# Copies back to token order issued by two engines instead of one, casts of two tiles on ScalarE, and a tile-by-tile wait

## What was changed

Of the 16 small copies of each lot, SyncE issues those of token phases 0 and 1, GpSimd those of 2 and 3. Everything that waited for a lot waits for both parts. On GpSimd the first half's copies stand ahead of the reload of the residual and the second half's behind it. ScalarE casts all eight channel blocks of tiles 1 and 2 of the first normalisation, instead of every second one. TensorE's wait for the three normalised tiles ahead of each half of the second mixer becomes three waits, each ahead of the first product that reads the tile.

```diff
     def cast_by_act(it, c):
-        return it.i == 0 and it.t < 3 and c % 2 == 1
+        return it.i == 0 and it.t < 3 and (it.t > 0 or c % 2 == 1)
...
                 pe.wait_ge(*at("zb_act", it.key, it.nch - 1))
-                pe.wait_ge(*at("zb", it.key, it.nch - 2))
+                if not cast_by_act(it, it.nch - 2):
+                    pe.wait_ge(*at("zb", it.key, it.nch - 2))
...
                 for x, (a, b) in enumerate(itiles):
+                    if j == 0:
+                        pe.wait_ge(*at("hb", ("main", 1, 3 * h + x), 7))
...
-            for x in range(3):
-                pe.wait_ge(*at("hb", ("main", 1, 3 * h + x), 7))
...
                             act.wait_ge(*at(f"back0{g // 8}", "all"))
+                            act.wait_ge(*at(f"back_pool0{g // 8}", "all"))
...
             dve.wait_ge(*at(f"back{h}{j // 2}", "all"))
+            dve.wait_ge(*at(f"back_pool{h}{j // 2}", "all"))
...
+        def back_dma(h):
+            for jp in range(2):
+                pool.wait_ge(*at("cat4", h, 8 * jp + 7))
+                if h == 0 and jp == 0:
+                    pool.wait_ge(*at("pmix", *MIXES[-1]))
+                for f in (2, 3):
+                    for i in range(4):
+                        pool.dma_start(out=back[32 * i:32 * i + 32, h, 2 * jp:2 * jp + 2, f, :],
+                                       in_=cat4[32 * f:32 * f + 32, 8 * jp + i:8 * jp + 8:4, :]) \
+                            .then_inc(*done(f"back_pool{h}{jp}", "all" if (f, i) == (3, 3) else (f, i), by=16))
+
         def m0_out():
+            back_dma(0)
             pool.wait_ge(*at("conv", 1, 15))
             pool.wait_ge(*at("back01", "all"))
+            pool.wait_ge(*at("back_pool01", "all"))
             for t in range(3, NT):
                 pool.dma_start(out=hr[:, :, t * TT:(t + 1) * TT], in_=xT[:, :, t * TT:(t + 1) * TT]).then_inc(*done(f"xr{t}", by=16))
+            back_dma(1)
             for j in range(2):
                 pool.wait_ge(*at("back10", "all"))
+                pool.wait_ge(*at("back_pool10", "all"))
                 pool.tensor_copy(out=cat[:, j, HT:T].rearrange("p (m f) -> p f m", f=4), in_=back[:, 1, j]).then_inc(*done("nat_pool", 1, j))
...
                 sp.wait_ge(*at("cat4", h, 8 * jp + 7))
-                for f in range(4):
+                for f in range(2):
                     for i in range(4):
...
-                            .then_inc(*done(f"back{h}{jp}", "all" if (f, i) == (3, 3) else (f, i), by=16))
+                            .then_inc(*done(f"back{h}{jp}", "all" if (f, i) == (1, 3) else (f, i), by=16))
```

## The program it belongs to

```python
def mixer_ab(x, ...):                                     # layer 0
    h = x @ w_in + b_in
    a_val, a_gate, u_b = jnp.split(h, [D_A, 2 * D_A], axis=-1)
    a = a_val * jax.nn.sigmoid(a_gate)
    a = dwconv(a, conv_w, conv_b)                         # width 31
    a = jax.nn.silu(layer_norm(a, n_g, n_b))              # 512 channels
    p = multiscale_pool(u_b.reshape(bsz, length, N_POOL, POOL_C))
    p = jnp.einsum("blgc,gcd->blgd", p, pool_w).reshape(bsz, length, D_B) * pool_scale
    return jnp.concatenate([a, p], axis=-1) @ w_out + b_out

def mixer_c(x, ...):                                      # layer 1
    bg, cg, v = jnp.split(x @ w_in + b_in, 3, axis=-1)
    return (bg * dwconv(cg * v, conv_w, conv_b)) @ w_out + b_out

for i in range(DEPTH):                                    # DEPTH = 2
    m = mixer_ab(h, ...) if i % 2 == 0 else mixer_c(h, ...)
    h = layer_norm(DEEPNORM_ALPHA * h + m, ...)
    h = layer_norm(DEEPNORM_ALPHA * h + conv_glu(h, ...), ...)
```

## Where the time went without the edit

| engine | busy us | share of the span |
|---|---|---|
| TensorE (PE) | 1384.7 | 94% |
| VectorE (DVE) | 956.1 | 65% |
| ScalarE (ACT) | 781.1 | 53% |
| GpSimd (POOL) | 164.1 | 11% |

### One profiled run, no edit

How to read it: one execution, slowest core, us unless ns; L and a number is a source line. 1 busy time by engine, 2 the same in 40 slices (tenths; PEclk the granted TensorE clock), 3 DMA queues, 4 the chain that set the end, 5 groups by cost and what they waited for, 6 DMA issues and landing times.

```text
span 1473.7 us, 25459 instructions; the slowest of 8 cores (1466.9 to 1473.7 us)
## 1 busy us (share of the span) xinstructions
PE 1384.7 (94%) x9666; PEld 934.5 (63%) x9666; DVE 956.1 (65%) x1607; ACT 781.1 (53%) x1378; POOL 164.1 (11%) x284
## 2 busy tenths in 40 slices
PE   4999579999999999999899999999999999999996
PEld 2667346666666666666566666666666666666676
DVE  4555568687832587862378768758876237979656
ACT  1445565877720577850155345338786008676345
POOL 2000111111100111110001110111111001121100
PEclk9999899999999999999999999999999999999998
DMA  9464233744445344445424543534445454575423
GB/s 139 54 118 143 70 104 49 117 82 72 72 68 79 50 78 78 74 78 79 73 44 65 79 72 58 79 66 80 78 72 86 71 88 75 95 129 106 80 47 78
DMA packets 76964, 118.88 MB, mean 81 GB/s; under 512 B 5520, under 2 KB 40128, under 8 KB 76848
## 3 DMA queue, kind: packets, MB, share of 16 engines
q0 software_dynamic: 59696, 99.82, 42.7%
q1 hardware_dynamic: 17152, 17.44, 5.0%
HBM read 200.21 MB, written 8.39 MB: 142 GB/s over the span
## 4 chain that ended last, share of the span: by engine, by line
PE 72%; DVE 14%; ACT 5%; issue 4%; SPq 3%; DMA 2%; POOL 0%; DVEq 0%; ACTq 0%; POOLq 0%
PE ps L431 50%; PE ps L648 15%; DVE hr L1101 3%; SPq L1592 3%; PE ps L688 2%; DVE hr L1104 2%; DMA hb<-xT 2%; PE ps L554 1%; PE ps L494 1%; DVE arena L1325 1%; DVE cb L1336 1%; DVE cb L1398 1%; DVE arena L1391 1%; ACT cb L972 1%; DVE arena L1408 1%
## 5 line engine op out<-in xcount | busy, mean ns | idle before, releaser
L431 PE MATMUL ps<-hb,ringA 128*128 128x344 bf16 (+9 forms) x5952 | 878.7, 310 | 45.0 <-DMA hb<-xT 21.1
L431 PEld LDWEIGHTS ps<-hb,ringA 128*128 128x128 bf16 x5952 | 584.1, 98 | 334.7 <-issue 50.8
L781 ACT ACTIVATE hb<-hr,PT 128x344 bf16<-128x344 f32 (+6 forms) x144 | 96.4, 672 | 289.8 <-DVE hr L1104 289.7
L648 PE MATMUL ps<-arena,ringB 128*128 128x344 bf16 (+5 forms) x1584 | 231.5, 307 | 1.4 <-DVE hr L1349 0.9
L911 ACT ACTIVATE gb<-ps,PT 128x344 bf16<-128x344 f32 (+5 forms) x264 | 144.4, 547 | 165.9 <-PE ps L431 157.3
L648 PEld LDWEIGHTS ps<-arena,ringB 128*128 128x128 bf16 x1584 | 153.0, 97 | 78.9 <-issue 3.0
L1456 POOL DMA_DIRECT2D ringA<-wA x130 | 92.9, 715 | 756.2 <-PE ps L431 592.3
L1349 DVE SCALAR_TENSOR_TENSOR hr<-hr,DT,ps 128x344 f32<-128x344 f32 (+5 forms) x72 | 40.4, 568 | 152.1 <-PE ps L648 152.1
L1336 DVE SCALAR_TENSOR_TENSOR cb<-gb,PT,cb 128x1017 f32<-128x1017 bf16 (+3 forms) x60 | 77.1, 1285 | 75.3 <-ACT cb L914 75.3
L1325 DVE SCALAR_TENSOR_TENSOR arena<-ps,PT,cb 128x330 bf16<-128x330 f32 (+3 forms) x180 | 94.8, 568 | 47.4 <-PE ps L431 37.6
L914 ACT ACTIVATE cb<-ps,DT,PT 128x330 f32<-128x330 f32 (+3 forms) x180 | 114.0, 634 | 0.0
(11 more groups left out here) (141 smaller groups left out, 1244.3 us busy)
## 6 DMA issues: line engine op xcount, KB each, us to landing
ringA<-wA POOLq DMA_DIRECT2D x130, 512.0 KB, 6.5
ringB<-wB POOLq DMA_DIRECT2D x27, 704.0 KB, 8.1
hb<-xT POOLq DMA_DIRECT2D x6, 688.0 KB, 33.4
hr<-xT SPq DMA_DIRECT2D x2, 2064.0 KB, 8.8
hr<-xT POOLq DMA_DIRECT2D x3, 1376.0 KB, 15.5
outT<-hr SPq DMA_DIRECT2D x2, 1376.0 KB, 6.6
hb<-wB POOLq DMA_DIRECT2D x10, 256.0 KB, 9.0
hr<-hr SPq DMA_DIRECT2D x64, 32.2 KB, 2.9
```

What stands on the lines that cost most here:

```text
L431: mm = pe.matmul(ps[b][:, 0:n], lhs(k), rhs(k), start=(k == 0), stop=(k == nk - 1))
L648: mm = pe.matmul(ps[where[e]][:, 0:b - a], ringB[:, (B0[s, h] + oc) % RB, k, :], hid[:, k, a - lo:b - lo], start=(k == 0), stop=(k == NFC ...
L781: act.activation(out=hb[:, c, it.a:it.b], in_=it.src(c), func=AF.Identity, bias=pcol(bname, off + c), scale=pcol(gname, off + c)) \
```

## On the chip

The edit saved 1.1% of the run time.

After the change the kernel takes 1461.49 us (median of 4 runs, 1461.05 to 1463.03), beside 1479.76 us (1478.18 to 1481.28) in the runs of before taken with them: ratio 0.9885, 95% interval 0.9874 to 0.9897, so 15 to 19 us less. The profiled execution took 1461.05 us.

What follows compares the result with a forecast made beforehand. Around the first mixer's end it held the kernel bound by SyncE's issue of small copies, not TensorE. About 7 us off the first wait and 3.8 us off the second, together 10.8 us, gave 1468.7 us, range 1463 to 1475.

Steps and rivals of the forecast that it cites:

- the second mixer's wait: Start of the second mixer: waiting tile by tile for normalised tiles, claimed to find them long done, priced at nothing.
- main cause: Around the first mixer's end: SyncE's issue of the small copies binds, not TensorE; splitting them takes off 10.8 us together.
- The first wait: TensorE's 9.52 us idle behind the second sixteen copies, first half: about 7 us off, all on the path.
- GpSimd's copies: Second pair, first half: GpSimd's eight at 0.71 us each end near 166 us, landed near 168.5 us.
- The second wait: Second half: copies land some 15 us earlier, so TensorE's idle 3.8 us behind VectorE's 5.05 us goes.
- The casts: First normalisation: eight moved casts put 4.5 us on ScalarE, relieve VectorE; priced at nothing, perhaps 1 us either way.

## Review

### Why the prediction was right on the copies and wrong on the second mixer's wait

It forecast 1468.7 us with a range of 1463 to 1475 us; the kernel took 1461.5 us. Direction and main cause were right; one part, priced at nothing, was worth 3.2 us; the rest of the miss of 7.2 us is small excesses of the other parts and a difference between two sets of runs of before.

**The main cause is the issue of the small copies on one queue.** Before, SyncE issued 64 copies, one every 0.6 to 0.7 us, while VectorE, and TensorE behind it, waited for them. With SyncE and GpSimd each issuing half, and nothing else changed, the kernel's ratio is 0.9924 (0.9899 to 0.9949), 11.2 us of 1477; the stretch that holds the copies is 10.4 us shorter as a mean of the eight cores. The prediction had 10.8 us for it. That two issuers make the gain in the first half was shown by putting all 64 copies on GpSimd: VectorE's last copies of that half then began 28.7 us after ScalarE's load of the swish's table, hardly less than the 30.3 us of before, against 22.6 us with two issuers. Nor did the transfers themselves queue in that half: on core 5 before, a copy took 1.9 us from issue to landing, as the least and as the median of all 64; the longest, 6.3 us, are in the second half, beside the reload of the residual. The Trainium skill says in "DMA: Bandwidth & Descriptors", section "Issuing engines are not separate DMA queues", that starting DMAs from several engines saves only the time that the sequencer takes to initiate them, usually small beside the DMA itself. The trace agrees with what is saved and not with "usually": here one issue was 0.6 us and its landing 1.9 us, but 32 issues in a row made 21 us.

**The first wait, forecast at 7 us, measured 7.7.** GpSimd's copies were expected at 0.71 us each, the price of its weight loads, so 5.7 us for eight. The first eight took 4.28 us, 0.53 us each. Of the second eight, on which the wait hangs, seven took 0.53 to 0.60 us and one 2.53 us, 6.30 us in all. That they ended near 166 us, as forecast, was luck: a price too high by a third made up for one held-up issue that the sum did not have. TensorE's idle time just ahead of the projection fell only from 9.52 to 5.69 us, because the earlier natural copies also ended an idle time of 3.48 us that TensorE had before it: 3.83 and 3.48 make 7.3.

**The second wait, forecast at 3.8 us, measured 2.7** (10.4 less 7.7). It vanished as forecast: VectorE's idle time of 5.05 us ahead of the second half's copies, and TensorE's of 3.80 us behind it, are zero after. But the forecast took the 3.80 us of the slowest core, whose waits were the longest of the eight: TensorE's had a mean of 2.3 us (0.51 to 3.80), VectorE's one of 3.7 us (1.90 to 5.05).

**The casts, priced at nothing with 1 us either way, were right as far as these runs can tell.** Alone they gave a ratio of 0.9994 (0.9977 to 1.0011), and 0.7 us in the stretch where they stand.

**The step that failed is "the tile by tile wait of the second mixer finds its tiles long done: nothing".** They are not done: TensorE idled 4.95 to 4.98 us for the third tile at the start of the second mixer on all eight cores. The normalisation that runs in the background of the stage before does one channel block every 12.9 us there, whenever VectorE comes to it, and four of the last tile's eight blocks are finished only behind that stage. With the waits taken one by one, and nothing else changed, the ratio was 0.9978 (0.9963 to 0.9993), 3.2 us. In its own stage it was worth 5.2 us: 3.3 us of idle time (4.95 against 0.27 and 1.40) and the rest from the clock, which had fallen to 0.81 over the 9 us behind that idle time and no longer does. In the same run the last stage took 1.6 us longer, with TensorE's clock lower there; why is open. The prediction gave no row for its "long done"; TensorE's idle time of 4.95 us in the trace of before speaks against it.

**What is left lies within the spread of the runs.** Split, wait and casts alone give 11.4, 3.2 and 0.6 us by their medians, together 15.2; the medians 1477.4 and 1461.5 are 15.9 us apart. The 18.3 us of the first comparison stand against four runs of before whose median was 2.4 us higher than that of the 16 later ones, which themselves range from 1473.8 to 1482.4 us; no run shows more of the cause. The prediction's sum with the 3.2 us taken off as well would have been 1465.5 us, inside its range.

### What to carry to other kernels

A wait at the start of a stage for "all tiles" is worth a look at the timeline even where the producer was begun a whole stage earlier: a background chain that is paced by another engine's steps may run out of steps and end behind the stage. Where many small copies stand one behind the other, count issues times pitch before bytes, and read the pitch of each issuing engine from the very stretch; here a second issuer brought the consumer's last copies of the first half forward by 7.7 us. Read a wait on all cores before it goes into a sum, since the slowest core can be the one with the longest wait, as it was here.

### What the runs showed of the hardware that was not expected

**The same idle time cost the clock in some kernels and not in others.** In the second half of the last stage TensorE idles 2.5 us in every kernel. With the wait ahead of the second mixer as before, none of 24 cores (three kernels: before, the split alone, the casts alone) lost clock behind it, and the stretch up to the next statistics took 21.1 us on each of them; with that wait taken tile by tile alone, all eight cores did (22.5 to 22.8 us), seven of eight in the whole change, and four of eight with all copies on GpSimd. In one such stretch the granted clock was at half, 1.2 GHz, for part of 4 us (mean 0.60). What decides it, some 500 us after the only difference between two of these programs, was not found. How the second mixer waits can't be the rule by itself: an idle time of the same 2.5 us in the second half of f0 cost the clock on four to six of the eight cores in every one of the six kernels. Each kernel stands here by one profiled execution.

**GpSimd and VectorE held each other up.** In the three kernels in which GpSimd issues small copies, an issue took it 0.54 to 0.63 us, but for exactly one on each of the 24 cores: that one took 2.5 to 2.9 us and ended 0.22 to 0.23 us behind VectorE's first pair of bf16 copies. Core 5 after the change, by the timelines of the two engines:

```profile
161.58 2.49 DVE L1280 COPY arena<-ringB 128x1032 bf16<-128x1032 bf16 x2
161.76 2.53 POOL L1499 DMA_DIRECT2D ringB<-arena  x1
```

The other way round, on core 1 after the change, VectorE's copy of 1.31 us took 2.91 us when it began while GpSimd was at its own copies, until 202.53 us:

```profile
197.70 4.83 POOL L1514 COPY arena<-ringB 128x1032 bf16<-128x1032 bf16 x2 [5.09 <-DMA ringB<-arena]
...
200.80 2.91 DVE L1280 COPY arena<-ringB 128x1032 bf16<-128x1032 bf16 x1
...
206.14 1.31 DVE L1280 COPY arena<-ringB 128x1032 bf16<-128x1032 bf16 x1
```

It ended at 203.71 us, 1.18 us behind GpSimd's. So did all 15 copies of VectorE in these runs that began while one of GpSimd's two `natural` copies ran: each ended 1.17 to 1.19 us behind the end of the first or the second of them. The Trainium skill's "SBUF — State Buffer", section "SBUF: two separate sides", says that the port pair shared by VectorE and GpSimd is a lock that the first comer, GpSimd or a VectorE instruction in a 2-port mode, holds for its whole instruction while the other is blocked. The rows agree with it in both directions; in which mode VectorE's copies ran, no run shows, and the lock itself was not tested by a run of its own.
